# A reciprocal made earlier, a buffer of its own for one sum of squares, and casts and evacuations one step ahead, in a two-block transformer kernel

## The diff under test

The sum of squares of norm 3 gets a buffer of its own, `square_acc`, in place of `rms`, and its first add no longer waits for the earlier users of `rms`. The reciprocal of the convolution's root moves from the first pairs of the selected attention to the first pair of the window attention. The gate factors of the compressed attention are computed in one operation each for all four token tiles, ahead of the loop. ScalarE's cast of a weight tile comes earlier in its list for five tiles at four places (second key tile, both value tiles of the memory, second `va` tile, first branch tile), and `qk2`'s last evacuation comes before two exponentials.

```diff
@@ buffers
+        square_acc = at(2048, T)
@@ helper
+        def square_sum_in(idx):
+
+            return square_acc if idx == 3 else rms[:, :]
+
@@ gpsimd, add_square
                 pool.wait_ge(sq_ready, n + 1)
+                sum_ = square_sum_in(idx)
                 if k > 1:
                     pool.wait_ge(sq_summed, n - 1)
-                else:
+                elif idx != 3:
                     pool.wait_ge(rms_ready, idx)
                     pool.wait_ge(low_ready, splits_before(idx))
                     pool.wait_ge(normed, plain_norms[idx])
-                before = sq[:, (n - 1) % 2, :] if k == 1 else rms[:, :]
-                nc.gpsimd.tensor_tensor(rms[:, :], before, sq[:, n % 2, :], ALU.add).then_inc(sq_summed, 1)
+                before = sq[:, (n - 1) % 2, :] if k == 1 else sum_
+                nc.gpsimd.tensor_tensor(sum_, before, sq[:, n % 2, :], ALU.add).then_inc(sq_summed, 1)
@@ scalar
             def memory_highs(k):
 
+                if k == KD - 1:
+                    weight_high(first["mk"] + 1, ahead=0)
...
                 take(first["mk"] + k, mk[:, k, :], n=NM)
+            weight_high(first["mv"], ahead=0)
...
                              ACT.Copy).then_inc(evac_act, 1)
+            cast_upto(tile_of[first["vb"]] + 3)
             act_e.wait_ge(f_row, 1)
...
+            take(first["qk2"] + 7, qk2[:, 7, :])
             for i in range(2):
                 exponential(U_BAND, i, causal_blocks, lambda i: i)
-            take(first["qk2"] + 7, qk2[:, 7, :])
             weight_high(first["branch"])
             softmax(U_BAND, 32, causal_blocks, lambda i: i, begun=2)
+            weight_high(first["branch"] + 2, ahead=0)
             highs("ya", ya_split)
@@ vector, leave
-                link(v.reciprocal(by, total[:, col:col + heads]))
-                if gate is not None:
+                if not scaled:
+                    link(v.reciprocal(by, total[:, col:col + heads]))
+                if scaled:
+                    dve.wait_ge(head_out, group)
+                    by = rgate[:, col:col + heads]
+                elif gate is not None:
@@ vector, window attention
+            def conv_rstd(pair):
+
+                if pair == 0:
+                    dve.wait_ge(rms_ready, 2)
+                    link(v.reciprocal(rstd[:, :], rms[:, :]))
+
+            attend(U_WIN, 32, NH, win_blocks, win_bias, lambda i: i // NH * NH + nsa_unit(i)[1], window_out,
+                   after=conv_rstd)
@@ vector, compressed attention
+            link(v.reciprocal(rrec[:, 64:96], total[:, 64:96]))
+            link(v.tensor_tensor(rgate[:, 64:96].rearrange("p (t h) -> p t h", t=NT),
+                                 rrec[:, 64:96].rearrange("p (t h) -> p t h", t=NT), gsig[:, :, 0:24:3], ALU.mult))
             for t in range(NT):
                 dve.wait_ge(cmp_valued, t + 1)
-                leave(G_CMP + t, NH, 64 + NH * t, o_heads(t), gate=gsig[:, t, 0:24:3], adds=G_WIN + t)
+                leave(G_CMP + t, NH, 64 + NH * t, o_heads(t), adds=G_WIN + t, scaled=True)
@@ vector, selected attention
             def split_conv(pair):
 
-                if pair == 1:
-                    dve.wait_ge(rms_ready, 2)
-                    link(v.reciprocal(rstd[:, :], rms[:, :]))
@@ tensor, sum_over_partitions
-                mm(bank[7][:, :], ones, rms[:, :], start=True, stop=True).then_inc(sq_summed, 1)
+                mm(bank[7][:, :], ones, square_sum_in(idx), start=True, stop=True).then_inc(sq_summed, 1)
```

More of the change, by code:

```diff
@@ L1294, in norm, with leave @@
                         one.then_inc(normed, 1)
-            def leave(group, heads, col, where, gate=None, adds=None):
+            def leave(group, heads, col, where, gate=None, adds=None, scaled=False):
                 o = bank[4 + group % 2][:, 0:heads * HD].rearrange("p (h d) -> p h d", h=heads)
                 by = rrec[:, col:col + heads]
-                link(v.reciprocal(by, total[:, col:col + heads]))
-                if gate is not None:
+                if not scaled:
[4 more added lines that the diff above has]
+                elif gate is not None:
                     by = rgate[:, col:col + heads]
@@ L1381, in window_out @@
                 leave(G_WIN + t, NH, NH * t, o_heads(t), gate=gsig[:, t, 2:24:3])
-            attend(U_WIN, 32, NH, win_blocks, win_bias, lambda i: i // NH * NH + nsa_unit(i)[1], window_out)
+            def conv_rstd(pair):
[4 more added lines that the diff above has]
+                   after=conv_rstd)
             for t in range(NT):
```

## What the kernel has to compute

```python
# block 1, mixer
o_nsa  = g_cmp * o_cmp + g_slc * o_sel + g_win * o_win      # three attentions, 8 heads of 64
u = cc * cx
y = sum(conv_w[k] * u_pad[:, 2 - k: 2 - k + S] for k in range(3))
o_conv = cb * y
merged = concatenate([rmsnorm(o_nsa, gn_nsa), rmsnorm(o_conv, gn_conv)])
x = x + rmsnorm(merged @ w_out)
# block 1, memory attention: q from x, k and v from the normed memory (256 tokens)
k, v = split(rmsnorm(mem) @ wkv)
# block 2
y_a = chunk_band_attention(qa, ka, va, rel_bias)
y_b = sigmoid(ob) * rmsnorm(mlstm_chunkwise(qb, kb, vb, ib, fb))
y = sigmoid(ga) * (y_a @ w_branch_a) + sigmoid(gb) * (y_b @ w_branch_b)
```

## The kernel as it stood

| what | value |
|---|---|
| median of 3 runs | 2671.2 us |
| the profiled execution, its span | 2676.27 us, 2674.4 us |
| TensorE busy | 2545.3 us (95%) |
| VectorE, ScalarE, GpSimd busy | 1590.1 (59%), 978.5 (37%), 1301.5 us (49%) |
| chain that ended last, share of TensorE | 83% |
| TensorE idle for GpSimd's low part of a weight tile (line 739) | 24.0 us in 10 waits of one line, longest 5.4 |
| granted clock, 245 to 250 us | 0.88 |
| granted clock, 250 to 270, 270 to 275, 275 to 300 us | 0.50, 0.73, 1.00 |
| first add of norm 3 on GpSimd (line 727) | starts at 327.11 us, after 7.83 us idle behind VectorE's `mem_split` |
| VectorE idle in the window attention's start | 6.14 us, up to 185.07 us |
| two pairs of heads in the selected attention, on the chain: from 264.79 and from 276.19 us | 4.23 us, 2.95 us |
| 12 matmuls of 128x512 in `w_out` at full clock | 2.95 us |
| on the chain in the compressed attention, twice: reciprocal and product of a gate | 0.21 and 0.18 us, 0.12 and 0.18 us |

### Its profile

How to read it: one execution, slowest core, us unless ns; L and a number is a source line. 1 busy time by engine, 2 the same in 40 slices (tenths; PEclk the granted TensorE clock), 3 DMA queues, 4 the chain that set the end, 5 groups by cost and what they waited for, 6 DMA issues and landing times.

```text
span 2674.4 us, 33091 instructions
## 1 busy us (share of the span) xinstructions
PE 2545.3 (95%) x12621; PEld 2116.1 (79%) x12621; DVE 1590.1 (59%) x2530; ACT 978.5 (37%) x1585; POOL 1301.5 (49%) x666
## 2 busy tenths in 40 slices
PE   6999889899999899999999999999998999999998
PEld 4876665578878577678778999999998888888885
DVE  2125443654510742422268897999864598999985
ACT  3255535322222333532233333433433333333333
POOL 2450141244445242224533787555578676777761
PEclk9998899999999999999999999999999999999999
DMA  5420120355533221113312688789999899999992
GB/s 185 136 85 1 32 79 24 115 200 171 199 110 103 79 94 64 48 48 97 112 68 77 239 301 301 253 298 299 297 354 325 311 356 354 354 349 358 345 347 75
DMA packets 201789, 511.03 MB, mean 191 GB/s; under 512 B 17184, under 2 KB 100128, under 8 KB 199200
## 3 DMA queue, kind: packets, MB, share of 16 engines
q1 hardware_dynamic: 112176, 339.26, 36.0%
q0 software_dynamic: 36864, 134.23, 14.2%
q10 hardware_dynamic: 52592, 35.41, 4.2%
HBM read 456.41 MB, written 52.43 MB: 190 GB/s over the span
## 4 chain that ended last, share of the span: by engine, by line
PE 83%; DVE 6%; POOL 4%; ACT 3%; DMA 3%; issue 1%; ACTq 0%; SPq 0%; DVEq 0%; POOLq 0%
PE bank L1851 69%; PE bank L2323 3%; PE bank L1950 3%; PE bank_and L1851 2%; POOL weight_split L751 2%; DMA ring<-weights 1%; POOL weight_split L739 1%; PE bank_and L1825 1%; PE bank L1940 1%; DVE rstd L1279 1%; PE bank L1836 1%; PE bank L1926 1%; PE bank_and L1926 1%; POOL arena L762 1%; DVE full L1282 1%
## 5 line engine op out<-in xcount | busy, mean ns | idle before, releaser
L1851 PE MATMUL bank<-h_split,weight_split 128*128 128x384 f32 (+1 forms) x5640 | 1160.1, 363 | 48.9 <-POOL weight_split L751 19.4
L1851 PEld LDWEIGHTS bank<-h_split,weight_split 128*128 128x128 f32 x5640 | 1012.3, 189 | 173.5 <-issue 30.1
L739 POOL TENSOR_TENSOR weight_split<-ring,weight_split 128x1024 fp32r<-128x1024 f32 x185 | 450.0, 2434 | 898.5 <-ACT weight_split L860 898.5
L1851 PE MATMUL bank<-late_weight_split,weighted_split 128*128 128x512 f32 x2268 | 529.4, 396 | 1.7 <-DVE weighted_split L1762 1.7
L1851 PEld LDWEIGHTS bank<-late_weight_split,weighted_split 128*128 128x128 f32 x2268 | 426.3, 188 | 104.8 <-issue 2.1
L762 POOL DMA_INDIRECT arena<-weights,arena x256 | 327.1, 1278 | 177.1 <-DVE arena L1615 126.9
L751 POOL TENSOR_TENSOR weight_split<-ring,weight_split 128x1024 fp32r<-128x1024 f32 x129 | 310.0, 2403 | 78.2 <-ACT weight_split L1167 76.6
L1167 ACT ACTIVATE weight_split<-ring 128x1024 fp32r<-128x1024 f32 x130 | 137.6, 1059 | 414.9 <-PE bank L1851 367.3
L860 ACT ACTIVATE weight_split<-ring 128x1024 fp32r<-128x1024 f32 x185 | 194.7, 1053 | 248.3 <-PE bank L1851 213.1
L1167 ACT ACTIVATE late_weight_split<-ring 128x1024 fp32r<-128x1024 f32 x126 | 133.7, 1061 | 265.3 <-PE bank L1851 264.1
L751 POOL TENSOR_TENSOR late_weight_split<-ring,late_weight_split 128x1024 fp32r<-128x1024 f32 x63 | 165.3, 2623 | 130.4 <-ACT late_weight_split L1167 130.4
(11 more groups left out here) (324 smaller groups left out, 2849.1 us busy)
## 6 DMA issues: line engine op xcount, KB each, us to landing
ring<-weights SPq DMA_DIRECT2D x497, 512.0 KB, 4.4
expert_acts<-arena SPq DMA_DIRECT2D x128, 192.0 KB, 4.3
gates_spread<-arena ACTq DMA_DIRECT2D x24, 1024.0 KB, 8.5
arena<-gates_spread SPq DMA_DIRECT2D x16, 1536.0 KB, 10.6
arena<-expert_acts SPq DMA_DIRECT2D x128, 192.0 KB, 7.2
arena<-weights,arena POOLq DMA_INDIRECT x256, 7.1
xT<-x_t ACTq DMA_DIRECT2D x8, 256.0 KB, 5.7
arena<-bias_sel ACTq DMA_DIRECT2D x1, 2048.0 KB, 7.6
```

What stands on the lines that cost most here:

```text
L739: nc.gpsimd.tensor_tensor(w_split[:, (count - 1) % 2, 1, :], ring[:, n % RING, :], w_split[:, (count - 1) % 2, 0, :], ALU.subtract).then_i ...
L1851: ins = mm(*args, start=start, stop=stop)
```

## Expected

TensorE, busy 95% of the span, bounds the kernel, so only its idle time and the clock lost behind it can be won. Terms sum to 28.6 us, 26 us after new waits: 2645 us, range 2636 to 2658.

## On the chip

New time over old: 0.9884, so faster.

The kernel takes 2643.28 us (median of 4 runs, 2638.28 to 2643.73) against 2672.74 us before (median of 4, 2670.55 to 2676.95). The ratio is 0.9884, with a 95% interval of 0.9866 to 0.9902: 1.16% faster. The profiled executions differ by 32.5 us of span (2674.4 and 2641.9 us), somewhat more than the medians (29.5 us).

The account below looks back on a forecast made before the run.

Parts of the forecast that it names:

- The reciprocal leaves the chain: Selected attention: the convolution's reciprocal, alone on the chain of waits, moves to where VectorE was idle; all 3.28 us go.
- The clock: Selected attention: without the idle time around the reciprocal TensorE's clock stays up; 6 us, at three chances in four 4.5 us.
- The gates of the compressed attention made ahead: Compressed attention: computing the gate factors ahead of the loop gives 0.8 us.
- A buffer of its own for the third norm's sum of squares: Output projection: GpSimd adds earlier, 5.39 us idle shrink to some 1.3, with faster matmuls behind; 5.2 us in the sum.
- The cast of the memory's second key tile, one step earlier: Memory's keys: removes 2.9 of 4.15 us of wait; VectorE's residual adds then limit; 3.5 us with the clock's part.
- Second block, casts one step earlier: Second block: earlier casts shorten TensorE's waits for split weight tiles and the slow clock behind: 4.8 and 5.9 us.
- the second value tile: Second block's values: an earlier cast removes 3.10 us of wait and 1.7 us of slow clock, 4.8 us.
- the first branch tile: Second block, first branch weight tile: an earlier cast removes 3.44 us of wait and 2.5 us of slow clock, 5.9 us.
- the evacuation ahead of the banded attention: Second block, before the banded attention: the early evacuation gives 0.6 us, as the table load stays.
- 2.6 us that new waits would take back: Whole kernel, no place named: new waits take back some of the 28.6 us sum, leaving a forecast gain of 26 us.
- The way to slower: Clock falls elsewhere, staying half through an attention; two stretches beside half the gain lost: near 2680 us; slower: chance 0.02.

## Review

### Why the prediction was right

The forecast was 2645 us, and the kernel took 2643.3 us: 29.5 us gained where 26 were forecast. The direction held, and so did the mechanism of each larger step (an idle stretch of TensorE and the slow clock behind it go together), but one term was clearly too small, others were too large, and the smallest cannot be seen. That the total came so near is in part luck: the terms for the stages changed add up to 28.6 us and the stages show 31.5, with 12.9 us for 8.6 in the attentions and 4.8 for 3.5 in the memory's keys and values against 4.4 for 5.2 in the output projection and 9.4 for 11.3 in the second block.

**Main cause of the measured outcome: idle stretches of TensorE went, and half-clock stretches with them.** The change takes no arithmetic from TensorE, yet its busy time fell by 17.9 us. The largest single part is the moved reciprocal. This is the convolution's reciprocal on VectorE, made earlier, in the window attention. Moved alone in the kernel before, it made the attention stages 13.1 us shorter (126.5 to 113.4 us) and the kernel 9.4 us faster by the medians, 12.8 us by the ratio to the runs beside it (8.0 to 17.7). Of that at most 3.9 us are the reciprocal's own delay: with it put back and TensorE fed dummy matmuls beside it, the stages took 117.4 us against 113.6 us, and with it put back alone 136.3 us. The rest is clock. Next come ScalarE's casts of weight tiles one step ahead, with the evacuation: put back, they cost 15.4 us in two stages, and 12 us in the kernel's time, as the ratios to before have it (0.9929 against 0.9884, times 2672.7). With the third norm's sum of squares back in the shared buffer, the output projection took 4.3 us more.

**The reciprocal leaves the chain: 3.3 us.** Right as far as the runs tell: at most 3.9 us. In its new place it runs from 182.95 to 186.30 us, while TensorE still multiplies the last token-major tile. Nothing waited for it there: VectorE's next operation starts 0.89 us behind it, when TensorE's first logits of the next pair are done.

**The clock: 6 us if it stays up, counted at 4.5 us.** This is the term that was mis-sized. In the two profiles, 12.9 us in the stage less 3.9 us at most leave 9 us at least. The prediction took 22 us at half clock and sized them by two pairs of heads, 4.23 us at half and 2.95 us at full clock. Those pairs are not alike. On the chain before, the one at 264.79 us has groups of 4 matmuls with the values, the one at 276.19 us groups of 6:

```profile
264.79 1.58 PE bank L1926 x4
266.37 1.04 PE bank L1950 x4
...
269.02 1.58 PE bank_and L1926 x4
...
276.19 0.84 PE bank_and L1926 x4
277.04 0.81 PE bank L1950 x6
```

On the chain after, the pair like the first takes 2.28 us (257.54 to 259.82 us), at a clock of 1.00:

```profile
257.54 0.84 PE bank L1948 x4
258.39 0.59 PE bank L1972 x4
...
259.82 0.84 PE bank_and L1948 x4
```

So 22 us at half clock cost about 10 us by the like pair (an estimate: 22 less 22 times 2.28 over 4.23), and 6.7 us by the unlike one. The limit by other engines, which the prediction also reckoned with, hardly came: the chain after runs through TensorE alone from 253 to 276 us, and from 265 to 270 us TensorE finished 36 matmuls at full clock and 20 at half. And the half clock isn't always that short: in two of the three profiles that had one it lasted for 44 us and the stage took 136 us, 18.9 us more than with the dummy matmuls. The Trainium skill says in "TensorE: Matmul & The Clock Gate", section "What's actually happening", that the throttled level is the default and activity releases it. This trace agrees in part: the clock came back while TensorE worked, within 7 us under the dense matmuls behind the weight waits, but under the small matmuls of the attention it stayed at 0.50, which is 1.2 of 2.4 GHz, for 24 to 44 us, though TensorE is recorded busy for 5.00 of 5 us in nearly all of it.

**The gates of the compressed attention made ahead: 0.8 us.** The two gates did leave the chain: from the first to the second group of dummy matmuls in that attention it is 10.0 us after and 10.7 us before. But made ahead alone in the kernel before, they changed the time by a ratio of 1.0002 (0.9985 to 1.0019), and with the reciprocal moved the attention stages take 113.6 us with them and 113.4 us without. The gain is not shown.

**A buffer of its own for the third norm's sum of squares: 5.2 us.** The output projection shows 4.4 us, and 4.3 us with it undone. TensorE's wait of 5.39 us became 1.52 us and a new one of 0.61 us a tile later, together 0.8 us more than the 1.3 us that were to stay. The slow matmuls behind it did go (3.05 us for what took 4.59).

**The cast of the memory's second key tile, one step earlier: 3.5 us with the clock's part.** The stage gained 4.8 us. The prediction named the right new limit, VectorE's residual adds; but they also ended sooner, and that step it had not. Before, they ended 20.8 us after the start of the norm's reciprocal, and the next reciprocal came 5.4 us later, held up by TensorE's sums of squares behind the late value tiles; after, the adds end at 18.7 us and it comes 2.6 us behind them. Two microseconds of the gain are thus VectorE's: in the kernel before, three of their sixteen operations took about 2.8 us and not 0.7, beside a GpSimd subtraction, and two do so after. VectorE before, where the reciprocal comes, then GpSimd and VectorE after:

```profile
385.11 0.69 DVE L1292 TENSOR_TENSOR xT<-xT,arena 128x512 f32<-128x512 f32 x1
391.17 3.35 DVE L1279 RECIPROCAL rstd<-rms 128x512 f32<-128x512 f32 x1 [5.37 <-ACT rms L803]
```

```profile
354.65 2.84 POOL L745 TENSOR_TENSOR weight_split<-ring,weight_split 128x1024 fp32r<-128x1024 f32 x1 [1.32 <-ACT weight_split L866]
355.30 2.74 DVE L1303 TENSOR_TENSOR xT<-xT,arena 128x512 f32<-128x512 f32 x1
...
358.73 0.69 DVE L1303 TENSOR_TENSOR xT<-xT,arena 128x512 f32<-128x512 f32 x1
...
371.00 3.35 DVE L1290 RECIPROCAL rstd<-rms 128x512 f32<-128x512 f32 x1 [2.60 <-ACT rms L809]
```

The add that elsewhere takes 0.69 us took 2.74 and ended 0.55 us after the subtraction did (357.49 us). The Trainium skill describes this in "SBUF — State Buffer", section "SBUF: two separate sides": the two engines share a pair of ports under an exclusive lock, and the one that comes second waits for the whole instruction. This trace agrees, with the 2.74 us: the subtraction had started 0.65 us before the add.

**Second block, casts one step earlier: 4.8 us for the second value tile, 5.9 us for the first branch tile, 0.6 us for the evacuation ahead of the banded attention, 11.3 in all.** Measured in the stage: 9.4 us, and 10.5 us with all of them undone. Both waits for a low part went whole (3.10 and 3.44 us, the second but for 0.50), and 12 matmuls behind the second took 3.00 and not 5.49 us. From the end of the matmuls ahead of the banded attention to its dummy matmuls it is 4.2 us after and 4.8 us before, the 0.6 us of the evacuation. Together the terms were too large by a sixth at most.

**2.6 us that new waits would take back.** The changed stages don't show them as a sum, as they gave 31.5 us for 28.6. What is seen is small: the new wait of 0.61 us, 0.9 us in the memory attention at a lower clock, and a half clock for 3.4 us from 292.5 us, in the transposes of the merged heads, where the kernel with only the reciprocal moved has none; its attention stages took 113.4 us, against 113.6. Against that stand 2.2 and 1.6 us in the feed-forward and the experts, stages that nothing in the change touches. In the eight kernels the feed-forward took 395.6 to 401.3 us, and the experts 1320.7 to 1325.7 us, so this part of the 32.5 us between the profiles is not shown to be the change's.

**The way to slower**, a half clock that falls in another attention for 20 us, did not come in the profiled run, and the times of the other three (2638.3 to 2643.6 us, against 2643.7) leave no room for it.

### What to carry to other kernels

Read a wait of TensorE together with the matmuls behind it: here 3 to 5 us of idle time cost another 1.5 to 2.5 us of slow dense matmuls, and 2.3 us ahead of an attention with small matmuls cost 9 us or more. So look first at the short gaps that stand ahead of light work, and if what causes one can't be moved, fill it: six dummy matmuls, 5.3 us of useless work, won back 18.9 us between the two profiles and 13 us between the medians. To size a stretch at half clock from pieces of the trace, take two pieces with the same instructions. An engine that works through one list makes others wait for whatever stands ahead in it; a buffer of its own for a sum, or a cast placed one step ahead, cost no time that the runs show, but check which engine then sets the end of the stage.

### What the runs showed of the hardware that was not expected

- The clock fell to 0.50 with 2.29 us of idle time in the selected attention, after small matmuls, and then stayed there for 24 us in one profile and 44 us in two, though TensorE's records show it busy for 5.00 of 5 us through nearly all of it. Behind idle times of 4.15 and 3.10 us in dense stages it was back within 7 us. A gap of 2.46 us among dense matmuls brought the half clock too: the 24 matmuls behind it took 4.62 us, and 3.11 us in the kernel after. What decides between 24 and 44 us is open. A pair of heads took 4.23 us on the chain at 0.50 and 2.28 us at 1.00, so small matmuls pay nearly the whole factor of two.
- Two short stages are the same to 0.1 us in every kernel that has them as after (memory keys and values 21.3 or 21.4 us in four kernels, output projection 45.8 us in four). Longer ones are not: the feed-forward took 395.6 to 401.3 us in the eight kernels, none of which changes it. Totals of the same kernel spread by 5 to 23 us, so the short stages tell what a part of 4 us is worth and the totals don't.
